# Inverse-denominator transposes of three attention stages moved from two steps after a group closes to the step that closes it

### What does this kernel compute?

```python
def gqa_attend(q, k, v):
    s = jnp.einsum('bqhgd,bkhd->bhgqk', q, k).astype(jnp.float32) * (GQA_HEAD_DIM ** -0.5)
    p = jax.nn.softmax(s, axis=-1).astype(v.dtype)
    return jnp.einsum('bhgqk,bkhd->bqhgd', p, v)

def mla_attend(q_nope, q_rope, k_nope, k_rope, v):
    s = (jnp.einsum('bqhd,bkhd->bhqk', q_nope, k_nope)
         + jnp.einsum('bqhr,bkr->bhqk', q_rope, k_rope)).astype(jnp.float32) * ((MLA_NOPE + MLA_ROPE) ** -0.5)
    p = jax.nn.softmax(s, axis=-1).astype(v.dtype)
    return jnp.einsum('bhqk,bkhd->bqhd', p, v)

# in both mixers: y = (o * jax.nn.silu(g)) @ p["w_out"]
# near: pr = jax.nn.softmax(sc, axis=-1); o = jnp.einsum('bhjqk,bjkhd->bjqhd', pr, vg)
```

### Which lines change?

On TensorE the transposes of the spread reciprocals (`inverses`) now stand right behind the last product with the values of their group, in step c+1 where unit c closes the group; before, they stood in step c+2, between the transposes of the exponentials and the products. On VectorE the multiplication by them, before in step c+2 as `divide`, now stands at the end of `finish` in step c+1. The ring of banks is numbered in the new order, and the loop has one step less. The number of instructions of each kind that compute is as before.

```diff
--- before.py
+++ after.py
@@ -252,7 +252,7 @@
         self.ring = {}
         for j in range(len(turns[0])):
             self.place(("turn", 0, j), j % 2)
-        for n in range(N + 2):
+        for n in range(N + 1):
             if n in self.turn_step:
                 for j in range(len(turns[self.turn_step[n]])):
                     self.place(("turn", self.turn_step[n], j), j % 2)
@@ -261,8 +261,8 @@
                     self.place(("weights", n, j), int(j == 0))
             if n in self.extra:
                 self.place(("extra", n), 1)
-            if n - 2 in self.closes and rows_to is None:
-                self.place(("inverse", self.closes[n - 2]), 0)
+            if n - 1 in self.closes and rows_to is None:
+                self.place(("inverse", self.closes[n - 1]), 0)
         self.by_place = {r: (act, k) for r, act, k in self.ring.values()}
         self.emptied = [sum(1 for _, a, _ in self.ring.values() if a == act) for act in range(2)]
 
@@ -385,12 +385,12 @@
                 weights(n)
             if n in self.extra:
                 extra(n)
-            if n - 2 in self.closes and self.rows_to is None:
-                inverses(self.closes[n - 2])
             if n == 1:
                 first("output")
-            if 1 <= n <= N:
+            if n:
                 values(n - 1)
+            if n - 1 in self.closes and self.rows_to is None:
+                inverses(self.closes[n - 1])
 
     def empty(self, eng, act, key, dst, scale=None):
         s, (r, by_act, _) = self.s, self.ring[key]
@@ -467,25 +467,19 @@
                 dve.tensor_tensor(self.rows_to(og), O[:, 0:k * self.dv].rearrange("p (z d) -> p z d", z=k),
                                   rc[:, og % 2, 0:k, 0:1].to_broadcast([P, k, self.dv]), ALU.mult).then_inc(s["o_done"], 1)
                 return
-            o = self.out_of(og)
+            o, r = self.out_of(og), ring["inverse", og][0]
             if self.gate:
                 chain(dve.tensor_tensor(o, O[:, lo:hi], o, ALU.mult))
             else:
                 chain(dve.tensor_copy(o, O[:, lo:hi]))
             dve.sem_inc(s["o_done"], 1)
-
-        def divide(og):
-
-            mine = self.members[og]
-            lo, hi = units[mine[0]][5] * P, (units[mine[-1]][5] + 1) * P
-            o, r = self.out_of(og), ring["inverse", og][0]
             dve.wait_ge(s["turned"], r + 1)
             dve.tensor_tensor(o, o, Tp[:, r % 3, lo:hi], ALU.mult).then_inc(s["emptied_dve"], 1)
 
         self.empty_turn(dve, 0, 0)
         for n in range(LEAD):
             highest(n)
-        for n in range(N + 2):
+        for n in range(N + 1):
             if self.combine is not None and n < N:
                 combined(n)
             if n + LEAD < N:
@@ -494,8 +488,6 @@
                 self.empty_turn(dve, 0, self.turn_step[n])
             if n < N:
                 self.empty_weights(dve, 0, n)
-            if n - 2 in self.closes and self.rows_to is None:
-                divide(self.closes[n - 2])
             if n - 1 in self.closes:
                 og = self.closes[n - 1]
                 k = len(self.members[og])
```

### What did one profiled run look like?

The page is one execution under the profiler, slowest core; times in us unless marked ns, Lnnn a source line. Parts: engine busy times, 40 slices in busy tenths (PEclk is TensorE's granted clock), DMA queues, the critical chain, the costliest instruction groups (busy, mean ns, idle before and its releaser), DMA issues.

```text
span 2085.8 us, 24033 instructions
## 1 busy us (share of the span) xinstructions
PE 1815.3 (87%) x9628; PEld 1013.2 (49%) x9628; DVE 731.7 (35%) x1431; ACT 521.5 (25%) x1102; POOL 150.2 (7%) x201
## 2 busy tenths in 40 slices
PE   7999878988887776776699999888899899799998
PEld 3333455544444433443364444666645544466663
DVE  2333575221131111021212145666622334555542
ACT  2111475210000001110023222554411233243430
POOL 1110000001111011110000023000000000200000
PEclk9999899989999999998799999999999999799999
DMA  7554936369999999999441231000020102000000
GB/s 244 203 193 167 185 52 129 119 241 362 395 395 395 396 395 395 395 395 394 156 148 41 81 121 41 1 1 2 4 90 0 51 36 81 21 1 1 1 22 41
DMA packets 149215, 333.18 MB, mean 160 GB/s; under 512 B 10096, under 2 KB 26608, under 8 KB 146672
## 3 DMA queue, kind: packets, MB, share of 16 engines
q1 hardware_dynamic: 138880, 310.56, 42.9%
q0 software_dynamic: 5120, 16.78, 2.0%
q10 hardware_dynamic: 5104, 4.30, 0.7%
HBM read 317.32 MB, written 14.30 MB: 159 GB/s over the span
## 4 chain that ended last, share of the span: by engine, by line
PE 41%; ACT 5%; DVE 2%; issue 2%; POOL 1%; ACTq 0%; DVEq 0%; POOLq 0%
PE tail_ps L1852 26%; PE tail_ps L324 7%; ACT arena L523 5%; PE tail_ps L336 3%; PE tail_ps L350 2%; PE tail_ps L309 1%; PE tail_ps L1860 1%; POOL extra L2389 1%; DVE tail_small L440 0%; PE tail_ps L370 0%; DVE arena L2348 0%; DVE side L205 0%; DVE arena L205 0%; ACT arena L205 0%; DVE arena L2349 0%
## 5 line engine op out<-in xcount | busy, mean ns | idle before, releaser
L992 PE MATMUL mix_ps<-arena 128*64 128x256 f32 x2048 | 273.1, 427 | 112.1 <-issue 57.5
L992 PEld LDWEIGHTS mix_ps<-arena 128*64 128x64 f32 x2048 | 171.9, 154 | 214.3 <-issue 103.3
L1852 PE MATMUL tail_ps<-arena 128*128 128x512 f32 x504 | 219.7, 592 | 0.1
L880 PE MATMUL mix_ps<-arena,side 128*128 128x512 f32 x384 | 175.2, 610 | 9.9 <-DVE side L1206 9.9
L440 DVE TENSOR_REDUCE tail_small<-tail_ps 128x1 f32<-128x768 f32 (+1 forms) x160 | 128.7, 846 | 154.1 <-PE tail_ps L324 154.1
L1852 PEld LDWEIGHTS tail_ps<-arena 128*128 128x128 f32 x504 | 95.1, 190 | 115.2 <-issue 114.7
L523 ACT ACTIVATE arena<-tail_ps,tail_small 128x768 f32<-128x768 f32 (+1 forms) x160 | 128.6, 814 | 5.5 <-DVE tail_small L440 5.5
L880 PEld LDWEIGHTS mix_ps<-arena,side 128*128 128x128 f32 x384 | 72.5, 194 | 112.0 <-issue 84.6
L1852 PE MATMUL tail_ps<-arena,side 128*128 128x512 f32 (+2 forms) x320 | 119.9, 535 | 0.0
L1004 PE MATMUL mix_ps<-arena 128*64 128x512 f32 x512 | 116.9, 598 | 1.6 <-issue 1.0
L336 PE MATMUL tail_ps<-consts,arena 128*128 128x128 f32 x832 | 107.4, 277 | 1.2 <-ACT arena L523 0.4
(11 more groups left out here) (343 smaller groups left out, 2214.9 us busy)
## 6 DMA issues: line engine op xcount, KB each, us to landing
arena<-in_w SPq DMA_DIRECT2D x96, 2048.0 KB, 18.0
arena<-in_l_w_in SPq DMA_DIRECT2D x22, 1024.0 KB, 7.3
arena<-in_l_w_mod SPq DMA_DIRECT2D x16, 1024.0 KB, 5.0
arena<-in_w_in SPq DMA_DIRECT2D x12, 1024.0 KB, 9.8
arena<-in_l_w_mod SPq DMA_DIRECT2D x16, 512.0 KB, 4.5
residual<-bias_blocks SPq DMA_DIRECT2D x32, 224.0 KB, 11.0
arena<-in_l_w_out SPq DMA_DIRECT2D x6, 1024.0 KB, 5.1
arena<-in_w_out SPq DMA_DIRECT2D x4, 1024.0 KB, 13.3
```

The source lines that it names most:

```text
L880: last = pe.matmul(ps[:, u % 4], oT[:, k, t * P:(t + 1) * P], weights.slot(W_IN[n, k // 4], 4, 512)[:, k % 4], start=(k == 0), stop=(k == ...
L992: last = pe.matmul(out[h * CAP:(h + 1) * CAP, 0:H2], x, wb[:, k, h * H2:(h + 1) * H2], start=(k == 0), stop=(k == DK - 1))
L1852: last = pe.matmul(out, lhs(k), rhs(k), start=(k == 0), stop=(k == K - 1))
```

### What were the times without the change?

| | |
|---|---|
| time, median of 3 runs | 2087.6 us (2084.34 to 2089.72) |
| the profiled execution's own time, and its span | 2087.6 us, 2085.8 us |
| TensorE matmul busy | 1815.3 us (87%) |
| VectorE, ScalarE, GpSimd busy | 731.7, 521.5, 150.2 us |
| gqa, 1299 to 1517 us: TensorE busy, granted clock | 190.16 of 218.00 us, 1.00 |
| mla and what surrounds it, 1800 to 2027 us: the same | 210.43 of 227.00 us, 0.97 |
| near, 286 to 355 us: the same | 57.40 of 69.00 us, 0.94 |
| idle time of TensorE before score matmuls (line 324), gqa form | 27.7 us, 26.6 of it until an exponential (line 523) |
| the same, mla form | 8.7 us, 8.0 of it until an exponential |

### Did it help?

Run time went up by 0.6%.

The kernel after takes 2099.68 us (2098.69 to 2100.2), the kernel before 2085.97 us on the same chip: a ratio of 1.006 with an interval of 1.0042 to 1.008, slower by 0.6%. All 13 executions of the kernel after that are on record lie between 2094.33 and 2104.78 us, with a median of 2099.45. The profiled execution has a span of 2100.8 us, 15.0 more than before.

| stretch | before, us | after, us | difference |
|---|---|---|---|
| diff and near | 122.5 | 125.0 | +2.5 |
| end of near to the first scores of gqa (output projection, experts, next projections) | 945.1 | 939.6 | -5.5 |
| gqa | 212.9 | 226.2 | +13.3 |
| gqa to mla | 292.0 | 291.9 | -0.1 |
| mla | 222.7 | 227.6 | +4.9 |

A forecast was written before the change was run, and what follows sets the result against it. TensorE was to pace gqa and mla, in turn with the loop from scores through exponentials to the next scores. Losses of 5.6, 1.2, 5.6 and 1.8 us sum to 14, for 2101.8; predicted 2101 us, range 2093 to 2108.

The forecast's parts named there:

- Context and token boundaries of gqa: In gqa, scores start 0.9 us later at context boundaries, 0.8 net at 7 (5.6 us); 8 token boundaries add 1.2 us.
- The step that failed: At the 8 token boundaries of gqa, transposes fall into TensorE's wait for exponentials: about 0.15 us each, 1.2 us.
- mla, forecast at 0.8 us a boundary: Scores of mla start 1.1 us later, the next step gives back 0.3 of 0.66: net 0.8 at 7 boundaries, 5.6 us.
- near, forecast at 0.6 us a boundary: In near the copy ends over a microsecond behind the last product, but exponentials pace: 0.6 at 3 boundaries, 1.8 us.
- The other side: Exponential waits swallow later scores; steps without transposes return 0.4 to 0.66 us at some 25 boundaries: about 2078 us; faster 0.05.
- VectorE free before the next maximum: VectorE, which now waits for the transposes, was to come free before the next maximum; no size given.

### Why was the prediction right, and where its parts were not?

The prediction was 2101 us in a range of 2093 to 2108; the kernel took 2099.7, 13.7 us more than the 2086.0 of before. The main cause is the one forecast: TensorE runs its instructions in order, and the transposes of a group's spread reciprocals now stand right behind the group's last product with the values, where the reciprocal on VectorE and the spreading copy on GpSimd are not done. TensorE waits for the copy up to 1.7 us at a boundary of gqa and 0.78 us at one of mla, and the next scores wait behind. With the transposes fed from a constant, so that nothing waits for the copy in gqa and mla, the time was 1.0008 of the kernel before (0.9993 to 1.0023), though the order was the new one in both stages (near kept the old one). But the sum came out right with the help of luck, in errors that cancelled: gqa lost 6.5 us more than forecast, while the stretch behind near, for which nothing was put down, came out 5.5 us shorter.

- **Context and token boundaries of gqa, forecast at 5.6 + 1.2 = 6.8 us.** The waits were sized well: with the clock kept at its upper level by added work in the pauses, six periods of gqa, each with one context and one token boundary, took 165.93 us against 159.74 before, 1.03 us a period and 7.2 us for seven. But the trace of the changed kernel lost 13.3 us in gqa. This is the term that was mis-sized: the forecast put nothing in it for the clock of TensorE, which had been 1.00 in this stage.
- **The step that failed: that the transposes at a token boundary of gqa cost next to nothing (0.15 us), since they fall into a wait.** At full clock that held: with only the token groups moved, the boundary cost 0.0 or 0.22 us. But the transposes were taken out of the step behind, where TensorE waits for exponentials, and that pause grew from 1.49 to 1.92 us. Behind it the granted clock fell in two of six periods from 1.00 to 0.94, eight score matmuls took 2.33 instead of 1.56 us, and gqa took 217.9 us instead of 212.9. With the whole change, whose context boundaries have a second pause of up to 1.7 us, it fell in five of six. With the eight product matmuls of each context unit issued twice, which shortened the pauses to 1.49 and 1.26 us, all six were back at 1.00 and gqa went from 226.2 to 222.1 us, although this added work. The Trainium skill, on the page "TensorE: Matmul & The Clock Gate", section "HAM oscillation — how this bites in real kernels", describes a loop whose waits for a transfer, there about 3 to 5 us long, leave the array idle, after which the clock is low and the next tile starts slowly. The traces here agree in kind but not in length, as shorter pauses were enough: the clock was 0.94 in periods with pauses of 1.92 us, and 1.00 throughout where none in the steady part was over 1.5 us.
- **mla, forecast at 0.8 us a boundary and 5.6 in all.** Its period went from 27.22 to 27.91 us, 0.69 a boundary, 4.8 us for seven: the scores came 1.06 us later, and the next step gave back 0.38 us. The pauses there are under a microsecond, and the clock stayed as it was (0.98 in both).
- **near, forecast at 0.6 us a boundary and 1.8 in all.** Its stretch lost 2.5 us, but this did not reach the end: the stretch behind it came out 5.5 us shorter in the profiled run. Of that, 3.2 us are one block of router matmuls that ran at the lower clock in the kernel before (6.88 us) and at the upper one after (3.66 us). The block took 3.66 us in all three traces with the new order in near, and with the old one 6.88 us in four and 4.00 us in one; whether the new order causes the shorter time, or chance, stays open, and where the other 2.3 us come from was not followed. With near and mla alone in the new order the time was 1.0009 of before (0.9995 to 1.0022).
- **The other side, a net gain from steps relieved of their transposes.** It did not come about. A step of mla without them falls back on the loop of exponentials, as forecast: its 0.66 us of transposes are gone, but the scores behind it now wait 0.18 us for exponentials, and it is 0.38 us shorter. And even with no wait for the copy, and with the clock held up, the time was 1.0001 of before (0.9991 to 1.0012), so that no gain shows.
- **VectorE free before the next maximum.** It was: at a context boundary of gqa, its multiplication behind the transposes began 0.1 us after the next scores had started, and the maximum still waited for TensorE.

Three things stay open. Whether the shorter stretch behind near belongs to the change is the first. The second: the added work shortened the pauses and raised the busy share at once, so that the runs don't tell which of the two the clock answers to. The third: the share of the clock in the total is not resolved by the totals: the whole change with the added work took 1.0052 of before (1.0033 to 1.007), without it 1.006 (1.0042 to 1.008). It rests on the traces, in which 4.74 us of gqa's six periods came back.

### What carries over to other kernels?

On an in-order engine, put the consumer of a chain over other engines at least the length of that chain behind its start, with work in between that is ready; here one step of the loop was enough, and taking it away cost 1.0 us a period of gqa, at full clock, and 0.7 at a boundary of mla. Work that stands in a pause costs no time, but it also shortens the pause: before it is moved out, look at how long the pause gets and whether the granted clock holds behind it. And a total that comes out as forecast does not bear out its terms; compare by stage and by period.

### What did the runs show of the hardware that was not expected?

The granted clock of TensorE fell behind pauses as short as 1.92 us in a stage where TensorE is 87% busy, and not behind each of them: in five of six periods with the whole change, in three with gqa alone, in two with the token groups alone, in three without the wait for the copy, and in none in the four kernels whose pauses in the steady part were 1.49 us at most. Adding 16 matmuls a period in the pauses made the stage 4.1 us shorter. A pause is not always needed: in the kernel before, TensorE was busy for all of the 8 us from 405 to 413 us, in the end with transposes and the router's matmuls of 36 columns, and in the next 8 us, in which it was as busy, its clock was 0.52. Equal stretches also differed by some 3 us between runs by where the clock fell: the same 32 router matmuls took 3.66, 4.00 or 6.88 us, and mla in the old order took 222.7 or 219.5 us.
